# Delta rule: gate rows in four row groups of partitions, spread into four banks of PSUM

### What does this kernel compute?

```python
beta = jax.nn.sigmoid(b.astype(f32))
g = -jnp.exp(a_log.astype(f32)) * jax.nn.softplus(a.astype(f32) + dt_bias.astype(f32))
...
G = jnp.cumsum(gi, -1)
decay = jnp.exp(jnp.where(tri_incl, G[..., :, None] - G[..., None, :], -jnp.inf))
kb = ki * bi[..., None]
M = jnp.einsum('bhid,bhjd->bhij', kb, ki) * decay * tri_strict
T = lax.linalg.triangular_solve(eye + M, ...)
eG = jnp.exp(G)[..., None]
u = T @ (vi * bi[..., None])
w = T @ (kb * eG)
v_new = u - w @ S
attn = jnp.einsum('bhid,bhjd->bhij', qi, ki) * decay
o = (qi * eG) @ S + attn @ v_new
g_last = G[..., -1]
S = S * jnp.exp(g_last)[..., None, None] + jnp.einsum(
    'bhcd,bhce->bhde', ki * jnp.exp(g_last[..., None] - G)[..., None], v_new)
```

### What was edited?

The eight gate rows are copied by three DMAs from partitions 0 to 7 to partitions 32, 64 and 96 and on. For each head, the spread reads another group of 32 partitions and writes another bank: `G` of head h to columns 0 to 127 of bank 4 + h, `beta` to columns 128 to 255. ScalarE reads the spread across the four banks. The rest of the decay in the chunk, formerly made as rows on VectorE for the whole half, is now made in each block as four columns. TensorE turns keys and values, which write banks 6 and 7, only after ScalarE and VectorE have read the spread.

```diff
-        self.V = Turn(c.marks("gate_by_vector", "y low soft decay sum left " + ...
+        self.V = Turn(c.marks("gate_by_vector", "y low soft decay sum " + ...
+    def sync(self, sp):
+        rows = self.c.proj[self.half.name][:, T_AB, :]
+        for _ in range(4):
+            yield
+        sp.wait_ge(*self.V.at("sum"))
+        for blk in BLOCKS[1:]:
+            sp.dma_start(rows[blk.start:blk.start + 2 * HEADS], rows[0:2 * HEADS]).then_inc(self.c.rows_copied, 16)
+        yield
...
-        dve.wait_ge(*self.V.at("sum"))
-        by_chunk = rows[0:4, 0:half.prompt].rearrange("p (c n) -> p c n", n=CHUNK)
-        v.tensor_tensor(rows[32:36, 0:half.prompt].rearrange("p (c n) -> p c n", n=CHUNK),
-                        by_chunk[:, :, CHUNK - 1:CHUNK].to_broadcast([4, half.prompt // CHUNK, CHUNK]), by_chunk,
-                        ALU.subtract).then_inc(*self.V("left"))
...
         c.delta_gates[half.name].over(pe)
+        pe.wait_ge(c.rows_copied, 16 * 3 * (half.index + 1))
...
-            t.transpose(c.ps[:, 7, 0:36], rows[0:36, tok], c.ident[0:36, 0:36]).then_inc(*did("cols"))
-            for out, first, name in ((A, 0, "g"), (B, HEADS, "beta")):
-                for h in range(HEADS):
-                    one = c.ident[0:8, first + h:first + h + 1].to_broadcast([8, P])
-                    last = t.matmul(out[:, h], one, rows[0:8, tok], start=True, stop=True)
+            t.transpose(c.ps[:, 4, 2 * P:2 * P + 2 * HEADS], rows[0:2 * HEADS, tok], c.ident[0:2 * HEADS, 0:2 * HEADS]
+                        ).then_inc(*did("cols"))
+            for n, name in enumerate(("g", "beta")):
+                for h, blk in enumerate(BLOCKS):
+                    part = slice(blk.start, blk.start + 2 * HEADS)
+                    row = blk.start + n * HEADS + h
+                    one = c.ident[part, row:row + 1].to_broadcast([2 * HEADS, P])
+                    last = t.matmul(c.ps[:, 4 + h, n * P:(n + 1) * P], one, rows[part, tok], start=True, stop=True)
                 last.then_inc(*did(name))
             yield
+            pe.wait_ge(S.sem, S.at(b, "bb"))
+            pe.wait_ge(V.sem, V.at(b, "rest"))
             for h in range(HEADS):
                 last = t.transpose(C[:, h], k[:, h], c.ident[:])
             last.then_inc(*did("kn"))
-            pe.wait_ge(S.sem, S.at(b, "ecols"))
             for h in range(HEADS):
                 last = t.transpose(E[:, h], x[:, h], c.ident[:])
             last.then_inc(*did("vn"))
-            pe.wait_ge(S.sem, S.at(b, "bb"))
             products(B, k, q).then_inc(*did("qk"))
-            pe.wait_ge(V.sem, V.at(b, "diff"))
             products(A, k, k).then_inc(*did("kk"))
...
-            act.wait_ge(T.sem, T.at(b, "cols"))
-            a(self.cols[:], c.ps[:, 7, 0:36], ACT.Copy).then_inc(*did("cols"))
-            a(self.ecols[:], c.ps[:, 7, 0:36], ACT.Exp).then_inc(*did("ecols"))
-            act.wait_ge(T.sem, T.at(b, "g"))
-            a(self.qeg[:], A, ACT.Exp).then_inc(*did("egb"))
             act.wait_ge(T.sem, T.at(b, "beta"))
-            a(self.bb[:], B, ACT.Exp).then_inc(*did("bb"))
+            cols = c.ps[:, 4, 2 * P:2 * P + 2 * HEADS]
+            a(self.cols[:], cols, ACT.Copy).then_inc(*did("cols"))
+            a(self.ecols[:], cols, ACT.Exp).then_inc(*did("ecols"))
+            a(self.qeg[:], c.ps[:, 4:8, 0:P], ACT.Exp).then_inc(*did("egb"))
+            a(self.bb[:], c.ps[:, 4:8, P:2 * P], ACT.Exp).then_inc(*did("bb"))
             act.wait_ge(V.sem, V.at(b, "diff"))
             a(self.dec[:], self.dec[:], ACT.Exp).then_inc(*did("dec"))
+            act.wait_ge(V.sem, V.at(b, "rest"))
+            a(self.rest[:], self.rest[:], ACT.Exp).then_inc(*did("rest"))
...
-            dve.wait_ge(S.sem, S.at(b, "egb"))
+            dve.wait_ge(S.sem, S.at(b, "bb"))
             for h in range(HEADS):
-                last = v.scalar_tensor_tensor(out=self.dec[:, h], in0=A[:, h], scalar=self.cols[:, h:h + 1],
+                last = v.scalar_tensor_tensor(out=self.dec[:, h], in0=c.ps[:, 4 + h, 0:P], scalar=self.cols[:, h:h + 1],
                                               in1=c.causal[:], op0=ALU.subtract, op1=ALU.add)
             last.then_inc(*did("diff"))
             v.tensor_copy(self.el[:], self.qeg[:, :, P - 1]).then_inc(*did("el"))
+            v.tensor_tensor(self.rest[:], c.ps[:, 4:8, P - 1], self.cols[:, 0:HEADS], ALU.subtract).then_inc(*did("rest"))
...
             dve.wait_ge(T.sem, T.at(b, "kn"))
-            v.tensor_tensor(self.kdc[:], C, per_head(self.ecols[:, 32:36]), ALU.mult).then_inc(*did("kdc"))
+            dve.wait_ge(S.sem, S.at(b, "rest"))
+            v.tensor_tensor(self.kdc[:], C, per_head(self.rest[:]), ALU.mult).then_inc(*did("kdc"))
```

More of the change, by code:

```diff
@@ L969, in __init__ @@
         self.S = Turn(c.marks("gate_by_scalar", "exp ln " + " ".join(f"l{i} e{i}" for i in range(8))), turn)
-        self.V = Turn(c.marks("gate_by_vector", "y low soft decay sum left " + " ".join(f"u{i}" for i in range(8))), turn)
+        self.V = Turn(c.marks("gate_by_vector", "y low soft decay sum " + " ".join(f"u{i}" for i in range(8))), turn)
         self.G = Turn(c.marks("gate_by_gpsimd", "mask0 mask1 " + " ".join(f"s{i}" for i in range(8))), turn)
@@ L1130, in __init__ @@
         self.x_top, self.tn = area("x_top", [P, HEADS, RUN]), area("inv_first", [P, HEADS, RUN])
-        self.cols, self.ecols = area("cols", [P, 36]), area("exp_cols", [P, 36])
+        self.cols, self.ecols = area("cols", [P, 2 * HEADS]), area("exp_cols", [P, 2 * HEADS])
+        self.rest = area("chunk_rest", [P, HEADS])
         self.beg, self.el = area("beta_decay", [P, HEADS]), area("chunk_decay", [P, HEADS])
@@ L1135, in __init__ @@
                          + " ks v o d")
-        self.S = c.marks("delta_by_scalar", "cols ecols egb bb dec " + " ".join(f"x{n}" for n in range(1, TOP))
+        self.S = c.marks("delta_by_scalar", "cols ecols egb bb dec rest " + " ".join(f"x{n}" for n in range(1, TOP))
                          + " x5 diagonal x6 v o")
-        self.V = c.marks("delta_by_vector", "beg diff el att decb mt blocks kdc vb part0 t0 n0 "
+        self.V = c.marks("delta_by_vector", "beg diff el rest att decb mt blocks kdc vb part0 t0 n0 "
                          + " ".join(f"inv{n}" for n in range(1, TOP)) + " first0 first1 t5 t6 past left s")
@@ L2696, in make_phases @@
     c.gla_state = c.at("gla_state", [P, HEADS, GDV], s0)
-    (c.delta_zeroed, c.delta_stored, c.window_k_turned, c.window_k_out, c.window_stored, c.gla_zeroed, c.gla_stored
-     ) = map(c.sem, "delta_zeroed delta_stored window_k_turned window_k_out window_stored gla_zeroed gla_stored".split())
+    (c.rows_copied, c.delta_zeroed, c.delta_stored, c.window_k_turned, c.window_k_out, c.window_stored, c.gla_zeroed, c.gla_stored
+     ) = map(c.sem, "rows_copied delta_zeroed delta_stored window_k_turned window_k_out window_stored gla_zeroed gla_stored".split())
     a_at, b_at = c.slot_at["a"], c.slot_at["b"]
```

### Where does the old version spend its time?

The page is one execution under the profiler, slowest core; times in us unless marked ns, Lnnn a source line. Parts: engine busy times, 40 slices in busy tenths (PEclk is TensorE's granted clock), DMA queues, the critical chain, the costliest instruction groups (busy, mean ns, idle before and its releaser), DMA issues. The chain is left out here.

```text
span 2868.2 us, 46925 instructions
## 1 busy us (share of the span) xinstructions
PE 2698.1 (94%) x20286; PEld 2380.9 (83%) x20286; DVE 1432.2 (50%) x2109; ACT 1114.0 (39%) x1614; POOL 308.3 (11%) x312
## 2 busy tenths in 40 slices
PE   7887878799998889999999999999999999999998
PEld 5666777677776678789999999998887788999997
DVE  6645565554444465446554435446546434634343
ACT  4534245743333454334443324335334323423333
POOL 2101000210000002014120002014201002100001
PEclk9987889899999899999999999999999999999999
DMA  5212111122241223422222334222233333333332
GB/s 161 63 45 90 38 31 49 48 67 68 67 116 52 84 73 109 121 82 73 68 72 83 89 96 142 82 82 67 74 118 125 118 96 88 118 96 89 96 89 74
DMA packets 424582, 243.85 MB, mean 85 GB/s; under 512 B 11494, under 2 KB 416349, under 8 KB 423856
## 3 DMA queue, kind: packets, MB, share of 16 engines
q1 hardware_dynamic: 424376, 240.85, 28.8%
HBM read 220.85 MB, written 21.10 MB: 84 GB/s over the span
## 5 line engine op out<-in xcount | busy, mean ns | idle before, releaser
L508 ACT ACTIVATE w_hi<-w_raw 128x1024 fp32r<-128x1024 f32 x384 | 406.2, 1059 | 1172.9 <-PE ps L590 1162.3
L590 PE MATMUL ps<-act_hi,w_hi 128*128 128x260 f32 (+1 forms) x2688 | 765.2, 339 | 45.0 <-DVE w_lo L514 39.7
L590 PE MATMUL ps<-act_hi,w_lo 128*128 128x260 f32 (+1 forms) x2688 | 727.7, 326 | 0.0
L590 PE MATMUL ps<-act_lo,w_hi 128*128 128x260 f32 (+1 forms) x2688 | 726.7, 325 | 0.0
L514 DVE TENSOR_TENSOR w_lo<-w_raw,w_hi 128x1024 fp32r<-128x1024 f32 x384 | 476.9, 1242 | 164.6 <-ACT w_hi L508 164.2
L590 PEld LDWEIGHTS ps<-act_hi,w_hi 128*128 128x128 f32 x2688 | 457.7, 194 | 106.3 <-DVE w_lo L514 42.5
L590 PEld LDWEIGHTS ps<-act_hi,w_lo 128*128 128x128 f32 x2688 | 456.7, 193 | 41.5
L590 PEld LDWEIGHTS ps<-act_lo,w_hi 128*128 128x128 f32 x2688 | 457.2, 194 | 40.6 <-issue 5.2
L590 PE MATMUL ps<-op_hi_a,w_hi 128*128 128x512 f32 x640 | 269.7, 421 | 13.8 <-DVE w_lo L514 9.2
L791 DVE TENSOR_TENSOR x<-x,ps 128x512 f32<-128x512 f32 (+1 forms) x160 | 110.6, 691 | 340.4 <-PE ps L590 340.2
L590 PE MATMUL ps<-op_hi_b,w_hi 128*128 128x260 f32 x1280 | 260.1, 284 | 0.0
(11 more groups left out here) (521 smaller groups left out, 2838.5 us busy)
## 6 DMA issues: line engine op xcount, KB each, us to landing
w_raw<-mlp_w_up SPq DMA_DIRECT2D x128, 512.0 KB, 4.0
w_raw<-mlp_w_down SPq DMA_DIRECT2D x128, 512.0 KB, 3.8
w_raw<-gla_w_in SPq DMA_DIRECT2D x48, 512.0 KB, 3.8
w_raw<-even_w_in SPq DMA_DIRECT2D x44, 512.0 KB, 3.8
w_raw<-even_w_out SPq DMA_DIRECT2D x16, 512.0 KB, 3.6
w_raw<-gla_w_out SPq DMA_DIRECT2D x16, 512.0 KB, 3.8
x_store_b<-x SPq DMA_DIRECT2D x2, 2080.0 KB, 9.4
x<-x_store_b SPq DMA_DIRECT2D x2, 2080.0 KB, 8.5
```

Source lines behind the costliest of these rows:

```text
L508: c.nc.scalar.activation(c.w_hi[:, slot], c.w_raw[:, slot], ACT.Copy).then_inc(c.hi_done, 1)
L590: last = t.matmul(c.ps[:, bank + i, 0:half.width], w[:, slot, k, :], x[:, k, half.cols(i)], start=(k == 0 and n == 0), stop=(k == KT - 1 a ...
```

### How fast was the old version?

| what | before |
|---|---|
| time, median of 3 runs | 2868.43 us (2860.97 to 2869.12) |
| the profiled execution: its time, its span | 2869.92 us, 2868.2 us |
| TensorE matmul busy | 2698.1 us (94%) |
| TensorE weight load busy | 2380.9 us (83%) |
| VectorE busy | 1432.2 us (50%) |
| ScalarE busy | 1114.0 us (39%) |
| GpSimd busy | 308.3 us (11%) |
| blocks of half a start (line 1201) | from 151.4 to 307.3 us |
| blocks of half b start (line 1201) | from 545.3 to 737.2 us |

### Did it help?

The edit hardly moved the run time (-0.31%).

| | before | after |
|---|---|---|
| median, 6 runs each | 2863.36 us (2860.97 to 2869.12) | 2856.3 us (2850.73 to 2858.39) |
| ratio to the kernel before, 95% interval | | 0.9969 [0.9955, 0.9984] |
| span of the profiled execution | 2868.2 us | 2854.9 us |
| TensorE matmul busy | 2698.1 us | 2675.8 us |
| VectorE busy | 1432.2 us | 1429.4 us |

What follows compares the result with a forecast made beforehand. TensorE was taken to bound the kernel where the change acts. Shorter spreads give 11.6 us, about 5 us of it not seen, so some 7 us remain: 2861.5 us, range 2854 to 2869 us.

Steps and rivals of the forecast that it cites:

- The size of the gain in the spread: Gate-row spread in eight blocks: about 0.8 us each, 1.2 us less, 2.2 us less at low clock; 11.6 us altogether.
- The doubt: In the spread: sharing between row groups, seen with small passes using a quarter of the columns, is not proved for 128.
- The new wait in half a: Before turning keys: second block waits 1.3 us and ends about even, fourth loses 1 to 1.5 us, first and third have room.
- The estimate of 3.4 us from the spread's end to the rest: ScalarE reads, then VectorE differences and small operations, would take about 3.4 us before keys may be turned.
- In half b nothing is lost.: Some 6 dense steps lie between, keys come 6 us or more after the spread, so the new wait costs nothing.
- The sum: Over all eight blocks: about 5 us of the 11.6 us are not seen, some 7 us remain.
- The strongest way to the other side: Passes don't overlap, new wait costs 1.5 to 3 us in three half-a blocks: 2874 us; chance of over 0.3% slower 0.06.
- The three copies: The DMA copies of the gate rows were claimed to lie off the path; no size given.

### Why was the prediction right, and where a step was not?

The prediction was a gain of some 7 us, 2861.5 us from 2868.4 us; measured were 2856.3 us from 2863.4 us, 7.1 us less, with 0.9969 [0.9955, 0.9984]; measured a second time the ratio was 0.9957 [0.9944, 0.997], some 12 us. The main cause is the one it named: products that read different groups of 32 partitions run beside each other. The 16 passes of a spread hold TensorE up for 0.69 us where it was 1.98 us. With everything else of the change left in and all products put back into one group, they took 1.95 us, and the kernel was 0.11% slower than the one before.

- The size of the gain in the spread. Foreseen: 1.2 us a block, 2.2 us at the low clock. Measured: 1.29 and 2.49 us; that is 6 x 1.29 + 2 x 2.49 = 12.7 us for eight blocks, for the 11.6 us of the estimate. The smaller turning of the gate rows adds 0.17 us and more a block, which had been left out. The doubt, that the sharing seen with 32 x 32 passes might not hold for 128 columns, fell. The Trainium skill, "TensorE: Matmul & The Clock Gate", section "Part 3: Packing small matmuls — row/col tiling", says that small products in distinct row groups run concurrently and gives 3.07 times for four of them with 512 columns. This case's trace agrees in kind: with 128 columns it is 1.98 / 0.69 = 2.9 times for four groups, and 1.98 / 1.14 = 1.7 times for two.
- The new wait in half a. Keys may be turned only when VectorE has made the rest of the decay, and three dense steps don't cover that. Foreseen: 1.3 us of wait in the second block, none in the third, a net loss of 1 to 1.5 us in the fourth. Measured: 0.47, 0.97 and 2.46 us. The loss in the fourth block came as foreseen: from turning the gate rows to the keys it took 5.59 us for 4.42 us, 1.2 us later; the second came out 0.8 us ahead instead of even. The estimate of 3.4 us from the spread's end to the rest was too long: it took 2.6 us (195.73 to 198.34). The third had less room than thought, since part of its 6.70 us from spread to keys before was low clock (a granted clock of 0.64 from 251.8 to 256.5 us, and 1.00 in the kernel after from 246.7 to 251.0). With three more dense steps in these blocks the wait fell to 0.2 us.
- "In half b nothing is lost." This step failed. It looked at the keys alone, which do have six dense steps of room. (The 6 us that it gave for them come from the first block, at the low clock; in the last two blocks the steps took 4.3 us, still more than the 2.6 us that the rest needs there.) In the second block of half b, a norm of the dense work has its last steps on ScalarE and VectorE right behind the block's reads of the spread. The change makes these reads start with the end of the spread and not with its beginning, so the norm's sum could come 8.9 us after the spread's start and not 7.8 us. TensorE was ready for it 2.7 us sooner, 1.3 us by the shorter spread and 1.4 us by dense products at a higher granted clock. It stood 3.7 us and then ran at a granted clock of 0.50. The block took 3.9 us longer than before instead of 1.5 us less. With three dense steps moved so that the norm comes first, that wait was gone and two blocks together took 4.1 us less; the same move in the kernel before gave 1.3 us, and its third block took 1.6 us longer.
- The sum. From the first spread of each half to the keys of its fourth block, the change won 5.5 us in half a (154.5 for 160.1 us; 153.0 us and so 7.1 in a second trace of the changed kernel) and 0.7 us in half b (197.4 for 198.1 us, in both traces), 6.3 to 7.8 us together; with the products in one group the same stretches took 161.9 and 202.9 us, 6.6 us more than before. So the four row groups are worth some 13 to 14 us (14.5 us between the times of these two kernels), and the new order takes back about half.
- The clock in half a, for which the prediction had no term. The shorter spreads and turnings give 6.9 us in that stretch and the new waits cost 3.9, which leaves 3.0 us, and 5.5 and 7.1 us were measured. The granted clock over the stretch was 0.85 before and 0.86 with the products in one group, 0.88 and 0.89 in the two traces of the changed kernel. It shows most in the third block; here are the windows from its spread to the next one's, for the kernel before, the changed kernel, and the changed kernel with one group (us; busy of TensorE matmul, its weight load, VectorE, ScalarE, GpSimd; granted clock; DMA share, GB/s). What of it the change itself brings is not separated:

```profile
249.80:307.48 57.68, 48.32 (x712) 44.45 (x711) 31.79 (x78) 17.56 (x29) 2.56 (x2) 0.85 0.25 75
246.06:301.19 55.13, 43.79 (x713) 40.12 (x714) 31.84 (x79) 17.43 (x30) 2.56 (x2) 0.91 0.26 78
248.44:305.87 57.43, 48.12 (x712) 44.29 (x713) 31.85 (x79) 17.49 (x30) 2.58 (x2) 0.85 0.24 75
```

- So the predicted total was right partly by luck. The gain in the spreads was somewhat larger than estimated, less low clock in half a added to it, and a loss in half b was left out. In the profiled executions another 6.9 us were won behind the delta rule's last keys (2117.6 for 2124.5 us), which no step of the prediction holds and whose cause is open.
- The strongest way to the other side, passes that don't overlap with the new waits on top, was laid at 2874 us. The kernel with one row group is that case. It took 2870.85 us, 3.9 us above the 2866.99 us of the kernel before measured beside it, for 5.6 us foreseen; its wait for the rest was 2.2 us in all, for the 4.5 to 9 us foreseen.
- The three copies, foreseen off the path: they were issued at 122.4 us in half a and 510.2 us in half b and took 0.6 to 0.8 us each, while TensorE came to its first spread at 152.2 and 539.9 us. No wait names them.

The step to learn from is that nothing would be lost in half b. A read that is moved later on ScalarE or VectorE delays not only its own consumer but all that stands behind it in that engine's program, and one of these was what TensorE needed next.

### What carries over to other kernels?

Products with few rows gain from being put into different groups of 32 partitions, each with a bank of its own: here 16 passes in 0.69 us for 1.98 us. The reads behind them must then be looked at as a whole: where TensorE gets through faster and the readers start later, count for every block what else stands behind these reads on each engine, and what TensorE asks of it. Where dense work is woven in, a few steps moved are cheap to try; three more steps between spread and keys in half a gave 0.9921 of the time of the kernel before, in place of 0.9957, here. Such a move acts on everything behind it, so one run of it doesn't say what the wait had cost.

### What did the runs show of the hardware?

Two row groups took 1.14 us and four took 0.69 us for the same 16 passes, so the gain isn't proportional to the groups, and it isn't exhausted with two. What the last part is bound by, loads of weights or something fixed, was not tested. Whether four groups could write to fewer banks wasn't tried either. The Trainium skill, "TensorEngine Tiling (Array Packing)", section "Gotcha 1: PSUM Pressure", says that different row tiles can't access one bank at the same time; no run here shows it.

The low clock in the second block of half b moved with the change, from the dense products (0.60 for 4 us) to the stretch behind the wait (0.50 for 4.2 us). With the norm put first, in the kernel after and in the one before, the rows of these stretches show 1.00; in the one before, the third block then shows 0.97 where it had 1.00. So the place of the low clock moved with the place of the pauses and of the dense work, and a wait of 3.7 us cost more than its own length: the norm's sum took 2.05 us for 1.02 us and the turning of the keys 1.06 us for 0.60 us.
